# First modulation unit ahead of the first norm's sums, with condition vectors loaded first

### Which function is being tuned?

```python
def _rmsnorm(x, g):
    xf = x.astype(jnp.float32)
    y = xf * lax.rsqrt(jnp.mean(xf * xf, axis=-1, keepdims=True) + RMS_EPS)
    return (y * g.astype(jnp.float32)).astype(x.dtype)
...
        mod = jax.nn.silu(c) @ p['w_mod'][i] + p['b_mod'][i]
        sh1, sc1, g1, sh2, sc2, g2 = jnp.split(mod[:, None, :], 6, axis=-1)
        hn = _rmsnorm(x, p['norm1_g'][i]) * (1.0 + sc1) + sh1
```

### What was edited?

The condition vectors are loaded first, on a semaphore of their own; `x` is issued between the second and third weight chunk and the constants between the third and fourth, each with its own semaphore. TensorE does unit 0 first, then the norm's sums, then unit 1. VectorE adds the eight squared tiles to one with three additions (4, 2 and 1 tiles wide) so that TensorE sums one tile: 3 blocks instead of 24. ScalarE and VectorE take unit 0's row and bias ahead of the root and its reciprocal. The bias of every unit becomes one `tensor_tensor` of 128 x 72 elements.

```diff
-        for hh in range(2):
-            for c in range(4):
-                m = 8 * unit + (hh + 2 * c)
-                last = nc.vector.tensor_scalar(
-                    flat[:, ds(m, 1), :], ps[:, bank:bank + 1, (2 + hh) * P + 32 * c:(2 + hh) * P + 32 * c + NC_],
-                    fb[:, ds(m, 1)], None, ALU.add)
-        last.then_inc(mod_ready, 1)
+        rows = slice(8 * unit, 8 * unit + 8)
+        turned = ps[:, bank, 2 * P:4 * P].rearrange("p (h c n) -> p c h n", h=2, c=4)[:, :, :, 0:NC_]
+        nc.vector.tensor_tensor(
+            flat[:, rows, :].rearrange("p (c h) n -> p c h n", h=2), turned,
+            fb[:, rows].rearrange("p (c h) -> p c h", h=2).unsqueeze(3).to_broadcast([P, 4, 2, NC_]),
+            ALU.add).then_inc(mod_ready, 1)
...
+    def first_square_sums(pe):
+        nm = norms[0]
+        pe.wait_ge(first_total, 1)
+        for b, c in enumerate(TOKEN_BLOCKS):
+            mm = nc.tensor.matmul(ps[:, nm.bank + b, 0:1], nm.sq[:, 0, c:c + P], ones[:, 0:1],
+                                  start=True, stop=True)
+        mm.then_inc(sums_ready, 1)
+        spread_tensor(pe, nm)
+
+    def first_total_vector(dve):
+        sq = norms[0].sq
+        for width in (4, 2, 1):
+            if width == 4:
+                dve.wait_ge(first_square, 2)
+            dve.drain()
+            last = nc.vector.tensor_tensor(sq[:, 0:width, :], sq[:, 0:width, :], sq[:, width:2 * width, :],
+                                           ALU.add)
+        last.then_inc(first_total, 1)
...
-        phase(G_MOD0, N_MOD_A, a["w_mod"])
+        for c in range(N_MOD_A):
+            g = G_MOD0 + c
+            if c == 2:
+                sp.dma_start(xT[:, :, :], a["x_t"]).then_inc(inputs_in, 16)
+            if c == 3:
+                sp.dma_start(consts[:, :], a["consts"]).then_inc(ident_in, 16)
+            sp.wait_ge(chunk_done, g + 1)
+            sp.dma_start(ring[:, g % RING, 0:2 * D], a["w_mod"][c]).then_inc(landed[g % RING], 16)
...
-        sp.dma_start(xT[:, :, :], a["x_t"]).then_inc(inputs_in, 16)
-        sp.dma_start(cT[:, :, :], a["c_t"]).then_inc(inputs_in, 16)
-        sp.dma_start(consts[:, :], a["consts"]).then_inc(inputs_in, 16)
+        sp.dma_start(cT[:, :, :], a["c_t"]).then_inc(cond_in, 16)
         load_weights(sp)
...
-        act.wait_ge(inputs_in, 48)
+        act.wait_ge(cond_in, 16)
         nc.scalar.activation(cT[:, :, :], cT[:, :, :], ACT.Silu).then_inc(silu_ready, 1)
+        act.wait_ge(inputs_in, 16)
         first_square_scalar(act)
+        mod_scalar(act, G_MOD0, 0, 0)
         root_scalar(act, norms[0])
-        with act.Fori(0, 2) as u:
-            mod_scalar(act, G_MOD0, u, u)
+        mod_scalar(act, G_MOD0, 1, 1)
...
-        dve.wait_ge(inputs_in, 48)
+        dve.wait_ge(inputs_in, 16)
+        dve.wait_ge(ident_in, 16)
         dve.drain().then_inc(x_ready, 1)
+        first_total_vector(dve)
+        dve.wait_ge(consts_in, 16 * N_CONST_LOADS)
+        mod_vector(dve, 0)
         first_rstd_vector(dve)
-        dve.wait_ge(consts_in, 16 * N_CONST_LOADS)
-        with dve.Fori(0, 2) as u:
-            mod_vector(dve, u)
+        mod_vector(dve, 1)
...
-        pe.wait_ge(inputs_in, 48)
-        all_square_sums(pe, norms[0])
-        with pe.Fori(0, 2) as u:
-            mod_tensor(pe, G_MOD0, u, u)
+        mod_sums(pe, G_MOD0, 0, 0)
+        pe.wait_ge(ident_in, 16)
+        mod_turn(pe, 0)
+        first_square_sums(pe)
+        mod_sums(pe, G_MOD0, 1, 1)
+        mod_turn(pe, 1)
```

More of the change, by code:

```diff
@@ L275, in program @@
     inputs_in, consts_in = sem("inputs_in"), sem("consts_in")
+    cond_in, ident_in = sem("conditions_in"), sem("constants_table_in")
     attn_consts_in = sem("attention_constants_in")
@@ L566, in program @@
              4: Norm(4, None, 0, 0, n_arena - KT * T, None)}
-    first_square, y_tile = sem("first_squares"), sem("output_tile")
+    first_square, first_total, y_tile = sem("first_squares"), sem("first_square_total"), sem("output_tile")
     TOKEN_BLOCKS = (0, P, T - P)
@@ L726, in last_norm_vector @@
                                            ALU.mult, ALU.mult).then_inc(y_tile, 1)
+    def first_square_sums(pe):
[15 more added lines that the diff above has]
+        last.then_inc(first_total, 1)
     def all_square_sums(pe, nm):
         for m in range(KT):
[L730 to L733, removed]
+            pe.wait_ge(sq_tile, KT * nm.i + m + 1)
             for b, c in enumerate(TOKEN_BLOCKS):
```

### What did one profiled run look like?

How to read it: one execution, slowest core, us unless ns; L and a number is a source line. 1 busy time by engine, 2 the same in 40 slices (tenths; PEclk the granted TensorE clock), 3 DMA queues, 4 the chain that set the end, 5 groups by cost and what they waited for, 6 DMA issues and landing times.

```text
span 1534.7 us, 31354 instructions
## 1 busy us (share of the span) xinstructions
PE 1378.1 (90%) x13001; PEld 1228.0 (80%) x13001; DVE 921.7 (60%) x1201; ACT 633.7 (41%) x694; POOL 151.3 (10%) x116
## 2 busy tenths in 40 slices
PE   5799799667787889999989989978999999999996
PEld 3688554355676679999979989967999999999996
DVE  0565734452424355453655586675788788788886
ACT  1444223320221133233222153344767767767762
POOL 0000034000000000001642030530000000000000
PEclk9899989866867989999989999997999999999996
DMA  7566699514124435444435342435788887888882
GB/s 266 209 235 232 227 385 394 203 71 187 53 94 156 148 136 193 138 158 162 149 108 189 135 127 83 164 125 184 292 315 298 308 324 294 308 310 303 303 300 106
DMA packets 48996, 321.27 MB, mean 209 GB/s; under 512 B 6064, under 2 KB 6208, under 8 KB 19904
## 3 DMA queue, kind: packets, MB, share of 16 engines
q1 hardware_dynamic: 41760, 292.32, 52.4%
q0 software_dynamic: 7136, 27.47, 4.8%
HBM read 315.38 MB, written 4.39 MB: 208 GB/s over the span
## 4 chain that ended last, share of the span: by engine, by line
PE 72%; issue 11%; DVE 7%; DMA 4%; ACT 4%; POOL 1%; DVEq 1%; SPq 0%; POOLq 0%; ACTq 0%
PE ps L341 35%; PE ps L2514 4%; PE ps L2515 4%; PE ps L2516 4%; PE ps L353 2%; PE ps L2465 2%; PE ps L503 2%; PE ps L1645 1%; PE ps L735 1%; ACT wexp L330 1%; DMA ring<-in_w_mod 1%; PE ps L1653 1%; PE ps L1074 1%; PE ps L1750 1%; DVE hT L2645 1%
## 5 line engine op out<-in xcount | busy, mean ns | idle before, releaser
L2434 DVE TENSOR_TENSOR wexp<-ring,wexp 128x2816 fp32r<-128x2816 f32 x98 | 302.9, 3091 | 66.2 <-ACT wexp L330 66.0
L330 ACT ACTIVATE wexp<-ring 128x2816 fp32r<-128x2816 f32 x98 | 250.2, 2553 | 25.9 <-PE ps L2516 25.2
L341 PE MATMUL ps<-hx_hi,wsplit 128*128 128x320 f32 x1088 | 252.0, 315 | 5.4 <-DVE hx_lo L686 2.6
L341 PEld LDWEIGHTS ps<-hx_hi,wsplit 128*128 128x128 f32 x1088 | 186.2, 190 | 14.3 <-issue 9.6
L2514 PE MATMUL ps<-wexp,xg_hi 128*128 128x352 f32 x512 | 168.5, 329 | 2.7 <-DVE xg_lo L2650 2.7
L341 PE MATMUL ps<-hx_lo,wsplit 128*128 128x320 f32 x544 | 169.5, 312 | 0.0
L330 ACT ACTIVATE wsplit<-ring 128x2048 fp32r<-128x2048 f32 (+1 forms) x60 | 119.7, 1995 | 120.0 <-PE ps L341 69.7
L2515 PE MATMUL ps<-wexp,xg_hi 128*128 128x352 f32 x512 | 165.0, 322 | 0.0
L2516 PE MATMUL ps<-wexp,xg_lo 128*128 128x352 f32 x512 | 164.9, 322 | 0.0
L341 PE MATMUL ps<-wexp,he_hi 128*128 128x256 f32 x704 | 128.6, 285 | 0.0
L320 POOL TENSOR_TENSOR wsplit<-ring,wsplit 128x2048 fp32r<-128x2048 f32 (+1 forms) x16 | 85.0, 5313 | 347.4 <-ACT wsplit L330 347.4
(11 more groups left out here) (408 smaller groups left out, 2516.4 us busy)
## 6 DMA issues: line engine op xcount, KB each, us to landing
ring<-in_exp_w SPq DMA_DIRECT2D x100, 1408.0 KB, 6.8
ring<-in_w_mod SPq DMA_DIRECT2D x48, 1024.0 KB, 7.7
ring<-in_ffn_gu SPq DMA_DIRECT2D x22, 1024.0 KB, 4.9
arena<-in_cache_k SPq DMA_DIRECT2D x64, 256.0 KB, 5.8
arena<-in_cache_v POOLq DMA_DIRECT2D x64, 256.0 KB, 5.7
ring<-in_w_in_o SPq DMA_DIRECT2D x16, 1024.0 KB, 4.9
ring<-in_w_in_e SPq DMA_DIRECT2D x13, 1024.0 KB, 5.4
ring<-in_ffn_down SPq DMA_DIRECT2D x8, 1408.0 KB, 6.0
```

Of the source, the lines that this page charges most:

```text
L330: return nc.scalar.activation(out, in_, ACT.Copy)
L341: mm = nc.tensor.matmul(out, u, v, start=first and p == 0, stop=last and p == 2)
L2434: eng.tensor_tensor(lo, ring[:, expert_slot(j), :], hi.bitcast(F32), ALU.subtract).then_inc(lo_exp, 1)
```

### How fast was the old version?

| | |
|---|---|
| median of 3 runs | 1532.54 us (1531.31 to 1534.33) |
| span of the profiled execution | 1534.7 us |
| TensorE busy | 1378.1 us (90%) |
| VectorE busy | 921.7 us (60%) |
| ScalarE busy | 633.7 us (41%) |
| first sums of squares on TensorE | 12.73 to 23.1 us |
| first product of unit 0, last of unit 1 | 25.89 us, 42.3 us |
| first projection matmul | 48.00 us |

### Faster or slower?

Run time went down by 0.98%.

The changed kernel takes 1519.01 us (1515.98 to 1521.95); beside it the kernel before took 1533.43 us (1531.31 to 1536.10). The ratio is 0.9902 with a 95% interval of 0.9883 to 0.9922: 14.4 us saved, where 11.7 were forecast. The profiled execution has a span of 1516.8 us, against 1534.7. By that the trace of the kernel before is one of an execution of about 1536.7 us (an estimate), some 3 us above the 1533.43, and a gain read along that trace to its end is too large by about as much.

What follows compares the result with a forecast made beforehand. The first 42 us were taken as a serial path: inputs, sums, unit 0, ring refill, unit 1. Start 9.2 us plus later biases 2.5 gives 11.7, from a median of 1532.54 to 1520.8 us; range 1516 to 1527.5.

Steps and rivals of the forecast that it cites:

- Step 1: Start: unit 0's last weight chunk lands at 20.9 us, as before, and its products take 2.1 us, to 23.0.
- Steps 2 to 4: Start, after unit 0: row copy and turn 1.3 us, six sum matmuls 1.3, root to spread 2.8, ending at 28.4.
- Step 5: Start: unit 1's 64 products follow the spread and take 5.64 us, ending at 34.0 against 42.3; gain 8.3 us.
- Step 6: Start: unit 1's bias in one instruction, 0.23 us plus 0.1 hand-over, instead of 1.5 us; gain 1.1 us.
- Step 7: Start: first input-projection chunk waits for the slot unit 1's first chunk frees, is split by 37.2 us; loss 0.2 us.
- Units 5 and 6: Later bias additions on the path: TensorE's waits there each 0.9 us shorter, 1.8 us together.
- Unit 8: Last recurrence tile: the bias stands ahead of a mask TensorE awaits, idle for 0.74 us; gain 0.7 us.
- The cover: Start: VectorE's three additions, some 2.9 us, are done by 21.3 and needed at 24.3, 3 us of cover.
- the late inputs: Rival at the start: x and constants complete only at 20.9, sums wait 1.9 us on VectorE; 1522.7 us, chance 0.06.
- The clock: Two start rivals: products stay at low clock, 1522.1 us, chance 0.16; clock rises early in unit 0, 1518.8, chance 0.14.
- handed back: Rival after the start: an unseen wait takes back the start's gain, leaving 2.5 us; 1530.0 us, chance 0.05.
- Only the start counts: Rival after the start: later biases give way to some other wait and gain nothing; 1523.3 us, chance 0.05.

Runs made afterwards that it cites:

- once more profiled kernel: The changed kernel, unchanged, measured and profiled a second time: 1523.60 us, ratio 0.9899 against the kernel before.
- the inputs put ahead: The changed kernel with x and the constants issued directly behind the condition vectors, ahead of all weight chunks: 1520.98 us, ratio 0.9890 against the kernel before.
- the unchanged kernel: The kernel before, with no edit, measured once more against itself: 1534.70 us, ratio 0.9983.

### Why the prediction held, step by step

The forecast was 1520.8 us, 11.7 us below; 14.4 were measured, inside the range. Mechanism and place of the start's gain were right; five terms were off, and that unit 1 ended at the predicted 34.0 us was luck.

- **Step 1** was 1.2 us early: unit 0's last chunk began at 22.09, not 20.9. It landed 17.9 us after its issue, against 16.4, and over the executions with the new start that chunk began anywhere from 20.74 to 22.09. I took one execution's landing as fixed.
- **Steps 2 to 4** held: from the end of unit 0's products (24.03) to the sums 1.13 us (1.3 forecast), sums 1.28 (1.3), from their end to unit 1 2.78 (2.8). Unit 1 began 0.8 us late.
- **Step 5** was mis-sized the other way: 64 products in 4.78 us, not 5.64, as the clock rose earlier on the way. The two errors cancel at 34.0, the predicted end, by chance. The once more profiled kernel (5.89 us) says that this term belongs to the execution, not to the change.
- **Step 6** held: one addition, 0.23 us, and the gain row 9.7 us sooner (9.4 forecast).
- **Step 7** was named and mis-sized: a loss of 0.2 was forecast and 1.2 measured. The transfer and the split cost what I took (4.78 and 1.91 us), but the chunk hangs on unit 1's *first* sixteen products, which were 0.7 us late, while the copy hangs on its *last*, which was not, and on its bias, which was 0.3 us sooner than forecast. The start gave 8.7 us (9.5 once more) where 9.2 were forecast.
- **Units 5 and 6**: each wait shrank by 0.93 us, as forecast (0.9). In time only 0.9 to 1.55 of the 1.8 us arrived in the kernels with the new helper, as the products there took 5.73 to 6.40 us where they had taken 5.42.
- **Unit 8** failed: 0.7 us forecast, nothing shown. The mask comes some 0.9 us sooner and TensorE still stands idle, 0.77 us, behind another wait. I had read an idle time beside a mask as the mask's. Which wait it is stays open; unit 7 shows no gain either, as forecast.
- **The span** was forecast as 1523.0, 2.2 us above the median, by carrying the difference of the kernel before over. That difference belonged to one execution: the span after is 1516.8, 2.2 us below its median.
- **The range** begins at 1516, where its terms (1518.8 less 1.5 and 0.3) give 1517.0; the measured time lies above both.
- **The cover** held: the vector total ran from 19.84 to 22.8 us and was first needed at 25.16; 2.97 us were forecast as 2.9. It started 1.4 us after the forecast's 18.4 (21.3 less 2.9), as the constants landed later, and cost nothing.
- **The table load** stood where the prediction put it, between row copy and root: 24.63 to 25.91, and the root followed at 26.48, 0.04 us behind the last sum's end. The Trainium skill's "ScalarE: Activation LUTs", section "What ACT_TABLE_LOAD costs", counts some 2.66 us for a switch; from the row copy's end (24.53) that would put the root at 27.19. The trace disagrees: from that end to the root were 1.95 us at most.

The rivals: the late inputs fall with the cover, and again with the inputs put ahead. The clock was both: low through unit 0 in the kernel after, high already at the sums (0.73 us for six) with the inputs ahead. The gain was not handed back: it was 8.7 us at 47 us and 9.0 at 179, and 9.5 and 10.8 the second time; over that stretch the other kernels with the new start range from a loss of 1.5 us to a gain of 1.5. "Only the start counts" was near: what repeats is the start plus 1.5 us, some 10.2 to 11.0 us, and 1.5 to 2.2 us that kernels with the new start gained behind 1228 us. There the last norm's 48 sums took 9.41 us in the kernel after at a mean granted clock of 0.56, and 10.40 before at 0.50; the six traces with the new start have 9.26 to 9.69 us at 0.54 to 0.58, the four with the old one 10.12 to 10.40 at 0.50 to 0.52. So the sums are shorter by the clock; why it is higher there is open. The rest of the 14.4, about 2 us, is no more than what the unchanged kernel differed from itself (0.9983, 2.6 us). One thing speaks for a share of the clock in it: the runs of each kernel with the new start have a mean granted clock of 0.926 to 0.929, those of each kernel with the old one 0.920 to 0.923. No experiment here parts that from chance along the way or prices it.

### What carries over to other kernels?

When a chain at the start has two links that each wait for the other's resource (here TensorE for the ring, the ring for TensorE), price them together: alone they gave the start 4.1 us and nothing, together some 9. After cutting a chain, look for what hangs on its *first* piece of work (a slot freed, a transfer started) and not only on its last; that is where the next bound was, and moving that first piece gave another 1.5 us at the start, too little to be seen in the time. An idle time beside an instruction is worth that instruction's saving only if nothing else ends later; where the trace names "issue" and not the instruction, count it as nothing in the sum and keep it as a bound.

### What did the runs show of the hardware that was not expected?

- The same bursts of products between transfers ran at either clock level in the same program: 1.07 us a chunk and 1.73 to 1.94 us in another execution, which cost the start 0.66 us. The Trainium skill's "TensorE: Matmul & The Clock Gate", section "HAM oscillation — how this bites in real kernels", has bursts between transfer waits at the lower rate each time; its waits are some 3 to 5 us long, those here 0.5 to 2.1, so it does not speak of this case. In three of the four traces with the old order three chunks ran at the lower level, in that of the earlier trace rows none, and no run here shows why.
- The clock column read 1.00 over the first 29 us in the kernel after, as it did before, while sixteen products took 1.93 us each time there, and 1.07 us at the upper level. Before its first change the column says nothing; the duration of a known product does.
- The first seven transfers of SyncE's queue, 6 MB, let unit 0's last chunk begin between 20.74 and 22.09 us in executions that send the same bytes in the same order; another order gave 21.65, no other place.
- An identical program's spans differed by 6 us, with the recurrence at a mean granted clock of 0.72 in one and 0.77 in the other.
- The start went with a difference in the clock behind it: from 35 to 180 us the granted clock was 0.95 in the four traces with the old start and 0.98 to 0.99 in the six with the new one. It was worth little there, as the gain changed by 1.6 us at most, up or down, between 47 and 179 us. No run shows why the clock differs.
